# The merge gates' matmuls and sigmoids placed in the chunk loop of the gated delta rule

**Profiler page.** How to read it: one execution, slowest core, us unless ns; L and a number is a source line. 1 busy time by engine, 2 the same in 40 slices (tenths; PEclk the granted TensorE clock), 3 DMA queues, 4 the chain that set the end, 5 groups by cost and what they waited for, 6 DMA issues and landing times.

```text
span 9374.0 us, 109529 instructions; the slowest of 8 cores (9293.5 to 9374.0 us)
## 1 busy us (share of the span) xinstructions
PE 6407.8 (68%) x43530; PEld 3827.1 (41%) x43888; DVE 2855.7 (30%) x7714; ACT 3082.6 (33%) x8124; POOL 132.8 (1%) x249
## 2 busy tenths in 40 slices
PE   1277767878755555455555555599967999999980
PEld 1144434434344444444444444244433444444430
DVE  0033321111145555555555555111133110010004
ACT  0244333232345555555555555100044000000004
POOL 0000000000000000000000000000000000000000
PEclk9977777878766666666666666799988999999875
DMA  9600011212000000000000000322243444444435
GB/s 167 147 19 19 14 33 39 48 36 52 18 31 3 19 20 3 19 4 19 14 8 19 3 19 4 91 45 49 61 125 104 77 77 94 90 77 77 80 92 197
DMA packets 131169, 495.59 MB, mean 53 GB/s; under 512 B 10720, under 2 KB 76640, under 8 KB 91104
## 3 DMA queue, kind: packets, MB, share of 16 engines
q0 software_dynamic: 42960, 297.94, 16.8%
q1 hardware_dynamic: 87696, 190.62, 5.9%
HBM read 652.23 MB, written 100.66 MB: 80 GB/s over the span
## 4 chain that ended last, share of the span: by engine, by line
PE 58%; DVE 16%; ACT 15%; DMA 7%; issue 3%; SPq 0%; DVEq 0%; ACTq 0%; POOL 0%; POOLq 0%
PE ps L832 11%; PE ps L1259 7%; PE ps L1241 7%; PE ps L1247 6%; PE ps L636 5%; DMA wada<-wada_lay 3%; PE ps L691 3%; PE ps L341 2%; PE ps L1096 2%; PE ps L1078 2%; PE ps L1084 2%; DVE i_Vall L821 2%; ACT i_Vall L819 2%; DVE i_V L815 2%; PE ps L1174 2%
## 5 line engine op out<-in xcount | busy, mean ns | idle before, releaser
L832 PE MATMUL ps<-i_Bh,cstb 128*128 128x128 bf16 x1024 | 155.7, 307 | 840.9 <-DVE i_Bh L786 840.9
L1259 PE MATMUL ps<-actT,wfo 128*128 128x512 bf16 x2756 | 679.3, 408 | 4.2
L1241 PE MATMUL ps<-hT,wfi 128*128 128x512 bf16 x2759 | 638.0, 382 | 20.9 <-DMA wfi<-wffi_lay 17.9
L1247 PE MATMUL ps<-hT,wfi 128*128 128x512 bf16 x2759 | 636.4, 381 | 3.1
L1244 ACT ACTIVATE sg<-ps 128x512 f32<-128x512 f32 x176 | 105.1, 597 | 1122.5 <-PE ps L1241 1122.5
L1004 PE MATMUL ps<-cstb,q_yb 128*128 128x128 bf16 x256 | 70.5, 275 | 584.9 <-DVE q_ssq L991 367.1
L1250 DVE TENSOR_TENSOR actT<-ps,sg 128x512 bf16<-128x512 f32 x176 | 121.7, 692 | 1126.0 <-PE ps L1247 1126.0
L636 PE MATMUL ps<-hT,wg 128*128 128x512 bf16 x2000 | 440.7, 380 | 30.5 <-DMA wg<-wgdn_lay 28.1
L832 PEld LDWEIGHTS ps<-i_Bh,cstb 128*128 128x128 bf16 x1024 | 88.1, 131 | 907.8 <-DVE i_Bh L786 907.8
L1259 PEld LDWEIGHTS ps<-actT,wfo 128*128 128x128 bf16 x2816 | 290.9, 103 | 367.1 <-issue 207.0
L1241 PEld LDWEIGHTS ps<-hT,wfi 128*128 128x128 bf16 x2816 | 276.9, 98 | 354.2 <-DMA wfi<-wffi_lay 17.9
(11 more groups left out here) (289 smaller groups left out, 13019.1 us busy)
## 6 DMA issues: line engine op xcount, KB each, us to landing
wfi<-wffi_lay POOLq DMA_DIRECT2D x88, 1024.0 KB, 8.0
wada<-wada_lay POOLq DMA_DIRECT2D x24, 2048.0 KB, 23.3
wfo<-wffo_lay POOLq DMA_DIRECT2D x32, 1408.0 KB, 10.4
wg<-wgdn_lay POOLq DMA_DIRECT2D x8, 3072.0 KB, 24.5
xTb<-xT SPq DMA_DIRECT2D x16, 1024.0 KB, 5.9
w2g<-wgate_lay POOLq DMA_DIRECT2D x16, 1024.0 KB, 8.5
xt<-x SPq DMA_DIRECT2D x16, 1024.0 KB, 4.8
x_s<-pre POOLq DMA_DIRECT2D x16, 1024.0 KB, 4.1
```

Of the source, the lines that this page charges most:

```text
L832: kb.op("pe", lambda e: e.matmul(pb.t[:, lo:lo + 128], lhsT, rhs, start=start, stop=stop), reads=rds, writes=[pb.r])
L1241: kb.op("pe", lambda e, k=k, w_=w_, pG=pG, gs=gs: e.matmul(pG.t[:, :], w_.t[:, k, 0:128], hT.t[:, k, gs], start=(k == 0), stop=(k == KC - 1)),
L1247: kb.op("pe", lambda e, k=k, w_=w_, pU=pU, gs=gs: e.matmul(pU.t[:, :], w_.t[:, k, 128:256], hT.t[:, k, gs], start=(k == 0), stop=(k == KC ...
L1259: kb.op("pe", lambda e, fc=fc, w_=w_, pY=pY, hf=hf: e.matmul(pY.t[:, :], w_.t[:, fc, :], actT.t[:, fc, hf * 512:(hf + 1) * 512], start=(fc ...
```

**Starting point.**

| what | value |
|---|---|
| runs, slowest core | 9322.96 and 9754.48 us |
| profiled execution | 9375.08 us, span 9374.0 us |
| TensorE (PE) busy | 6407.8 us, 68% |
| VectorE (DVE) busy | 2855.7 us, 30% |
| ScalarE (ACT) busy | 3082.6 us, 33% |
| mean DMA traffic | 53 GB/s |
| longest chain, by engine | PE 58%, DVE 16%, ACT 15%, DMA 7%, issue 3% |

**Task.**

```python
def token_mixer(h, w_in, ..., w_proj_moba, w_proj_gdn, w_out):
    proj = h @ w_in
    moba_qkv, gdn_qkv, gdn_z, gdn_b, gdn_a, gate_raw = jnp.split(proj, [o1, o2, o3, o4, o5], axis=-1)
    y_a = moba_attention(qa, ka, va, rel_bias)
    ...
    o = gated_delta_rule(qb, kb, vb, g, beta)          # chunked recurrence along the sequence
    ...
    y_b = o.reshape(B, S, GDN_V_W).astype(h.dtype)
    gate_a, gate_b = jnp.split(gate_raw, 2, axis=-1)
    merged = jax.nn.sigmoid(gate_a) * (y_a @ w_proj_moba) + jax.nn.sigmoid(gate_b) * (y_b @ w_proj_gdn)
    return merged @ w_out

def reference(...):
    mod = jax.nn.silu(c) @ w_ada[l] + b_ada[l]
    h = x * (1.0 + sc1) + sh1
    x = layer_norm(DEEPNORM_ALPHA * x + g1 * token_mixer(h, ...), ln1_g[l], ln1_b[l])
    h = x * (1.0 + sc2) + sh2
    x = layer_norm(DEEPNORM_ALPHA * x + g2 * swiglu(h, ...), ln2_g[l], ln2_b[l])
```

**Modification.** The change computes the 128 gate tiles (32 column groups by 4 token groups) in the chunk loop: `gate_unit` does one tile, and two units are issued at the end of each of the 64 passes that have a new pair. Each tile goes to the DRAM buffer `sgT_d` (in bf16), which was declared but unused. The merge stage loads two gate tiles for each of its 64 tiles instead of computing them, works with `t0` and `t1` in place, and stores its result on the gpsimd DMA queue instead of the sync one.

```diff
--- before.py
+++ after.py
@@ -749,6 +749,30 @@
                     o_.ybT = sb2(n + "ybT", [128, 512], BF16)
                     HQ.append(o_)
 
+                wgt = sb2("wgt", [128, KC, 256], BF16)
+                sgst = [sb2("sgst%d" % i, [128, 512], BF16) for i in range(2)]
+                print("sbuf remaining in GDN chunk phase", nc.sbuf_bytes_remaining)
+                gu = [0]
+
+                def gate_unit():
+                    u = gu[0]
+                    gu[0] += 1
+                    if u >= 128:
+                        return
+                    cc, g_, which = u // 8, (u % 8) // 2, u % 2
+                    if u % 8 == 0:
+                        kb.dma("pool", wgt.t[:].rearrange("p k c -> p (k c)"), wgate_d[cc], writes=[wgt.r])
+                    pg = nb()
+                    for k in range(KC):
+                        kb.op("pe", lambda e, k=k: e.matmul(pg.t[:, :], wgt.t[:, k, which * 128:(which + 1) * 128],
+                                                            hT.t[:, k, g_ * 512:(g_ + 1) * 512],
+                                                            start=(k == 0), stop=(k == KC - 1)),
+                              reads=[wgt.r, hT_all[k]], writes=[pg.r])
+                    st_ = sgst[u % 2]
+                    kb.op("act", lambda e: e.activation(out=st_.t[:], in_=pg.t[:, :], func=AF.Sigmoid),
+                          writes=[st_.r, pg.r])
+                    kb.dma("sp", sgT_d[which * 16 + cc][:, g_ * 512:(g_ + 1) * 512], st_.t[:], reads=[st_.r])
+
                 for j in range(8):
                     kb.dma("sp", qTg.t[:], gq_d[j], writes=[qTg.r])
                     kb.dma("sp", kTg.t[:], gk_d[j], writes=[kTg.r])
@@ -1039,6 +1063,9 @@
                             run_stage(*seqs[si_])
                             si_ += 1
                         prev_pair = cur
+                        if cp < NT // 2:
+                            gate_unit()
+                            gate_unit()
 
 
         if stop_after not in ("p0", "p1a", "p1b"):
@@ -1052,17 +1079,16 @@
                     kb.dma("sp", yaR.t[:, h, :], yaT_d[h], writes=[yaR.r])
                 for h in range(16):
                     kb.dma("sp", ybR.t[:, h, :], ybT_d[h], writes=[ybR.r])
-                wg_ = [sb3("w2g%d" % i, [128, KC, 256], BF16) for i in range(2)]
                 wa_ = [sb3("w2a%d" % i, [128, 8, 128], BF16) for i in range(2)]
                 wb_ = [sb3("w2b%d" % i, [128, 16, 128], BF16) for i in range(2)]
-                sga = sb3("sga", [128, 512])
-                sgb = sb3("sgb", [128, 512])
+                sga = [sb3("sga%d" % i, [128, 512], BF16) for i in range(2)]
+                sgb = [sb3("sgb%d" % i, [128, 512], BF16) for i in range(2)]
+                t0 = sb3("t0", [128, 512])
                 t1 = sb3("t1", [128, 512])
                 mst = [sb3("mst%d" % i, [128, 512], BF16) for i in range(2)]
 
                 def load2(cc):
                     i = cc % 2
-                    kb.dma("pool", wg_[i].t[:].rearrange("p k c -> p (k c)"), wgate_d[cc], writes=[wg_[i].r])
                     kb.dma("pool", wa_[i].t[:].rearrange("p k c -> p (k c)"), wpm_d[cc], writes=[wa_[i].r])
                     kb.dma("pool", wb_[i].t[:].rearrange("p k c -> p (k c)"), wpg_d[cc], writes=[wb_[i].r])
                 load2(0)
@@ -1073,36 +1099,27 @@
                     i = cc % 2
                     for g in range(4):
                         gs = slice(g * 512, (g + 1) * 512)
-                        pA, pB, pC, pD = nb(), nb(), nb(), nb()
-                        for k in range(KC):
-                            kb.op("pe", lambda e, k=k: e.matmul(pA.t[:, :], wg_[i].t[:, k, 0:128], hT.t[:, k, gs],
-                                                                start=(k == 0), stop=(k == KC - 1)),
-                                  reads=[wg_[i].r, hT_all[k]], writes=[pA.r])
-                        kb.op("act", lambda e: e.activation(out=sga.t[:], in_=pA.t[:, :], func=AF.Sigmoid),
-                              writes=[sga.r, pA.r])
-                        for k in range(KC):
-                            kb.op("pe", lambda e, k=k: e.matmul(pB.t[:, :], wg_[i].t[:, k, 128:256], hT.t[:, k, gs],
-                                                                start=(k == 0), stop=(k == KC - 1)),
-                                  reads=[wg_[i].r, hT_all[k]], writes=[pB.r])
-                        kb.op("act", lambda e: e.activation(out=sgb.t[:], in_=pB.t[:, :], func=AF.Sigmoid),
-                              writes=[sgb.r, pB.r])
+                        sa_, sb_ = sga[mi % 2], sgb[mi % 2]
+                        kb.dma("sp", sa_.t[:], sgT_d[cc][:, gs], writes=[sa_.r])
+                        kb.dma("sp", sb_.t[:], sgT_d[16 + cc][:, gs], writes=[sb_.r])
+                        pC, pD = nb(), nb()
                         for k in range(8):
                             kb.op("pe", lambda e, k=k: e.matmul(pC.t[:, :], wa_[i].t[:, k, :], yaR.t[:, k, gs],
                                                                 start=(k == 0), stop=(k == 7)),
                                   reads=[wa_[i].r, yaR.r], writes=[pC.r])
-                        kb.op("dve", lambda e: e.tensor_tensor(out=sga.t[:], in0=pC.t[:, :], in1=sga.t[:], op=ALU.mult),
-                              writes=[sga.r, pC.r])
+                        kb.op("dve", lambda e, sa_=sa_: e.tensor_tensor(out=t0.t[:], in0=pC.t[:, :], in1=sa_.t[:], op=ALU.mult),
+                              reads=[sa_.r], writes=[t0.r, pC.r])
                         for k in range(16):
                             kb.op("pe", lambda e, k=k: e.matmul(pD.t[:, :], wb_[i].t[:, k, :], ybR.t[:, k, gs],
                                                                 start=(k == 0), stop=(k == 15)),
                                   reads=[wb_[i].r, ybR.r], writes=[pD.r])
-                        kb.op("dve", lambda e: e.tensor_tensor(out=t1.t[:], in0=pD.t[:, :], in1=sgb.t[:], op=ALU.mult),
-                              reads=[sgb.r], writes=[t1.r, pD.r])
+                        kb.op("dve", lambda e, sb_=sb_: e.tensor_tensor(out=t1.t[:], in0=pD.t[:, :], in1=sb_.t[:], op=ALU.mult),
+                              reads=[sb_.r], writes=[t1.r, pD.r])
                         m_ = mst[mi % 2]
                         mi += 1
-                        kb.op("dve", lambda e, m_=m_: e.tensor_tensor(out=m_.t[:], in0=t1.t[:], in1=sga.t[:], op=ALU.add),
-                              reads=[t1.r, sga.r], writes=[m_.r])
-                        kb.dma("sp", mgT_d[cc][:, gs], m_.t[:], reads=[m_.r])
+                        kb.op("dve", lambda e, m_=m_: e.tensor_tensor(out=m_.t[:], in0=t1.t[:], in1=t0.t[:], op=ALU.add),
+                              reads=[t1.r, t0.r], writes=[m_.r])
+                        kb.dma("pool", mgT_d[cc][:, gs], m_.t[:], reads=[m_.r])
 
         def layer_norm_tile(pre, junk, st, lng, lnb):
             kb.op("dve", lambda e: e.memset(st.t[:, 0:2], 0.0), writes=[st.r])
```

**Forecast.** Both changed stages were taken as bounded by the order of work on TensorE. The chunk loop pays 500 us, the merge stage gives back 443, so 57 us slower on about 9350: 9405 us, range 9300 to 9560.

**After the run.** Run time went up by 0.76%.

| | before | after |
|---|---|---|
| median of all runs | 9526.6 us (10 runs) | 9756.51 us (11 runs) |
| fastest run | 9300.38 us | 9377.75 us |
| profiled execution | 9375.08 us, span 9374.0 us | 9376.31 us, span 9375.3 us |
| ratio after to before | | 1.0076, 95% interval 1.0056 to 1.0096 |

The change makes the kernel slower by 0.76%, about 71 us. The two medians lie higher and further apart than that because in most executions of either kernel some cores ran at a lower TensorE clock and took longer; the ratio leaves those executions out, and so does what follows. The two profiled executions differ by only 1.2 us because on core 0 of before the granted clock was 0.81 from about 8700 us on, in the last matmuls of the feed-forward, where core 6 of the same execution had 1.00; that lies behind everything that the change touches, and it made core 0 some 80 us longer than core 6.

A forecast was written before the change was run, and what follows sets the result against it.

The forecast's parts named there:

- The 32 matmuls fill no gap and nearly all their time is added: Chunk loop, pass end: TensorE works in order and its gaps lie elsewhere, so the gate matmuls' time is added.
- 7.8 us per pass: Chunk loop: 8.3 us for 32 gate matmuls less some 0.5 saved afterwards; 500 us in 64 passes.
- 5.88 us was taken for 16 matmuls: Gate matmuls in the chunk loop: 16 from a cold clock take 5.88 us, the next 16 3.45, 9.3 together.
- The step from 9.3 to 8.3: Gate matmuls of a pass: 2 us of TensorE work before them brings their time to 8.3 us.
- The 0.5: First matmuls after the gates in the chunk loop: the warmer clock saves some 0.5 us.
- predicted 423 us long and 443 given back: Merge stage: 866 us shrinks to 423 (some 90 loading, 63 tiles 327, one projection group 6), a gain of about 443.
- Both table switches per pass hide: ScalarE in the chunk loop: switches to sigmoid and back to exp, 1.28 us per load, expected to hide.
- 57 us slower: Whole kernel: 500 us paid in the chunk loop less 443 given back by the merge stage.
- Within 2%: Whole kernel: time changes by no more than 2% either way, chance 0.72.
- The way to a faster kernel: Chunk loop: extra work keeps the clock high through prep and behind; each pass wins back 3 us, about 9215 us.
- on about 9350 us of an undisturbed run: 9405 us: Whole kernel: 57 us added to an undisturbed run of about 9350 us gives 9405 us.
- 9560 as the upper end: Whole kernel: upper end of the predicted range 9300 to 9560 us.

**Why the prediction was right in its mechanism and wrong in its range.**

The main cause of the outcome: the gate matmuls were moved into a loop in which TensorE is idle half of the time, but to a point of it at which TensorE was not idle. Each of the 64 passes of the chunk loop pays for its 32 matmuls in full (8.17 us longer, 523 us in all, on core 0), while the merge stage gets back 443 us. Net that is 80 us on core 0 between the start of the loop and the end of the merge stage, 72 in the mean of the eight cores, and 0.76% of the kernel's time, some 71 us, by the ratio. The number that shows it is TensorE's wait in front of the prep matmuls, which open the work on each chunk and head: 841 us before, 851 after. With the same matmuls issued between these prep groups it was 324 us, and the kernel took 9072 us, 2.3% less than before on the same chip.

Point by point:

- "The 32 matmuls fill no gap and nearly all their time is added" was right. They hold TensorE for about 8.5 us in the pass shown and for 7.99 in the mean of the passes inside a head group (the loop goes through eight of them, eight passes each), and a pass grew by 8.17.
- The size, 7.8 us per pass (8.3 for the matmuls, less 0.5 that the warmer clock saves in the first matmuls after them), was 0.37 too small, 24 us over 64 passes. Its source was misread: 5.88 us was taken for 16 matmuls from the low clock, but the row shows 15, and the first weight load at 5912.76 says that the 16 took about 6.3, so that the 9.3 us of 32 are 9.7. The step from 9.3 to 8.3, for the work just before, had no working behind it, and the sum of the two came out near: 7.99. The 0.5 was about right too, since the second prep group follows the first 0.45 us sooner (4.39 us, before 4.84). What the sum had at nothing is the rest of the pass. In the 56 passes of core 0 that stay within a head group it is 0.12 us more from the shared matmuls to the first prep group and 0.30 more behind the fourth, and these passes grew by 7.99 us. The other 7 of the 63, between two head groups, grew by 9.6 us each there and by 7.6 to 9.3 on the other cores. What causes these remainders was not traced.
- The merge stage: predicted 423 us long and 443 given back. It was 422 us long (6422.4 to 6844.3) and gave back 443. The start behind the loads of yaR and ybR took 90.6 us where 90 was said.
- "Both table switches per pass hide" was right at this place: with Exp in place of Sigmoid, which leaves them out, the loop was 8.0 us shorter on core 0 and 3.8 in the mean of the cores, of a possible 164. It is not a rule: with the sigmoids right behind the prep groups the same two switches cost 170 us.
- The difference, 57 us slower, came out at 71 by the ratio and 80 by core 0. "Within 2%" was right, and the direction too.
- The way to a faster kernel, a clock kept high through prep, did not come about: the second prep group after the gates already took 0.61 us for its first four matmuls, as before, where the first one took 0.38.
- The step that failed is the last: "on about 9350 us of an undisturbed run: 9405 us", with 9560 as the upper end. The median of all 11 times was 9756.51 us, 197 above that end; only the four fastest, 9377.75 to 9380.89 us, lie inside the range. The spread was in the two times of before that were known (9322.96 and 9754.48 us), and the range was drawn as if only the lower of them counted: 57 us on the higher one is 9811. The other seven executions took 9728 to 10072 us, and seven of the ten of before took 9471 to 9754. What decides how long one of these takes stays open, and no term of the sum is about it.
- That the four fastest times lie within 28 us of 9405 is partly luck. The three shortest times of before are 9300.38, 9301.75 and 9322.96 us, so that a base of 9350 is 27 to 50 too high, and the difference is 14 too small.

**What to carry to other kernels.**

An engine's busy share over a stage says how much idle time there is, not where; in this kernel, where each engine works in the order of issue, work moved in filled it only when it was issued inside a gap, between an instruction and the one that waits for another engine. Look up in the timeline what stands on both sides of the point of insertion, and after the change read the same wait again: if it has not shrunk, nothing was filled. What goes with the moved work, here the evacuation and its function table switches, needs a place of its own on its own engine: at the pass's end the switches were nearly free, behind prep they cost 170 us. And count the weight loads beside the matmuls before a row is turned into a price: here the first gate matmul of each pass had no record. Where the times before lie 4.6% apart, a forecast of the median needs a base and a range that cover both.

**What the runs showed of the hardware.**

- ScalarE's table load did not wait for its activation's input. In the changed kernel it ran at 4639.10 us, its sigmoid at 4643.80, and nearly all of the 2.57 us of two loads per pass vanished in such waits (8.0 us of 164 were left on core 0, 3.8 in the mean of the cores).
- Where the switches were on the chain, each cost 1.35 us (169.7 us over 63 passes of two), and in the timeline the 1.28 us load followed within 0.01 us on the instruction before. The Trainium skill, "ScalarE: Activation LUTs", section "What ACT_TABLE_LOAD costs", puts 1283 ns for the load, which the traces show too, and about 2.66 us for a whole switch with its drain, which they don't: here a switch costs half of that.
- With gate matmuls in the prep gaps, the first 11 of a pass took about 4.7 us (ten records from 4646.31 to 4650.58, 0.427 us each, and a first matmul without a record) at a granted clock of 0.50, and the next 11 about 2.4, at 0.96. At 1.00 the prep matmuls between them were shorter too (the first four 0.40 us instead of 0.61).
- A trace can lack the first matmul of a group: of the 2048 gate matmuls the trace of the changed kernel has 1984, the first of each of the 64 passes missing, while the weight loads are all there.
